# Layer 0 of a four-layer backbone: the backward recurrence over the first half of the tokens runs inside the second half's MLP, one chunk every three units

## The chip, the cores and the metric

The kernel runs as one program on all 8 cores of one Trainium2 chip. Each core works on its own 2048 tokens and no core sends anything to another. The metric is the device time in microseconds (us) of the slowest core. In a core, TensorE (PE) multiplies matrices into PSUM, VectorE (DVE) and ScalarE (ACT) do the elementwise work, GpSimd (POOL) issues the loads of the weight stream, and SyncE (SP) issues all other DMAs. Each of the five runs its own list of instructions strictly in the order in which it is written, and waits on semaphores.

## The reference

Four layers. Layers 0 and 3 mix tokens with a gated linear recurrence (RG-LRU), layer 1 with a short convolution, layer 2 with pooling. Cut to layer 0:

```python
gate, rec = jnp.split(h @ w_in, 2, axis=-1)
xc = depthwise_conv(rec, conv_w, 2, 1) + conv_b
# for each direction, forward and backward in time:
r, ig = sigmoid(blockdiag(xc, w_a) + b_a), sigmoid(blockdiag(xc, w_x) + b_x)
a = exp(-8 * r * softplus(-lam));  u = sqrt(1 - a*a) * (ig * xc)
h_t = a_t * h_(t-1) + u_t                      # a scan over the tokens
out = (gelu(gate) * (h_f + h_b)) @ w_out
x = layer_norm(ALPHA * x + g1 * out)           # mixer residual
f = square(relu((x*(1+sc2)+sh2) @ w1 + b1)) @ w2 + b2
x = layer_norm(ALPHA * x + g2 * f)             # MLP residual
```

Every layer also needs a modulation vector: `silu(c) @ w_mod`, 48 tiles of 128 outputs per layer.

## The kernel before

**Tiling.** Channels lie on the 128 partitions, in 8 chunks `c`; tokens lie along the free dimension, in two halves of 1024 (`h` = 0 the first, 1 the second). A PE *unit* is one output tile of 128 channels by 1024 tokens: 16 matmuls of 128x512 for a contraction over 1024 channels, 64 for the second product of the MLP, which contracts over 4096, and 2 for a block-diagonal gate. A unit takes one of four PSUM banks, and waits until the bank's last content has been drained; where the statistics of a layer norm hold banks 2 and 3 (`narrow`), only two banks rotate.

**Layer 0's mixer** (`lru_both`, `lru`, `scans`). For each chunk PE makes `rec` and `gate` (2 units each) and 8 block-diagonal units; ACT drains them (L774 copies `rec`, L781 is the GELU, L804 the tanh), turns the gates into decays (L814 exp, L822 square, L828 square root); DVE convolves (L1117, L1121 x4), caps (L1147), forms `u` (L1154, L1167), scans forward (L1177) and backward (L1180) over all 2048 tokens, adds both (L1193) and multiplies by the GELU (L1196). The mixer keeps its arrays in the place of `x`, which therefore goes to HBM (`xsp`) and comes back.

**Behind the mixer** the order is: `out` (8 units) for half 1, `out` for half 0, then the MLP of half 1 (32 `up` units, ACT's relu L733 and DVE's square L1068 behind each; 8 `down` units), then the MLP of half 0. The layer norm of half 1 (`norm`: statistics by PE L472, 8 subtractions L1035, 8 multiplications L1041 on DVE, 8 modulated copies L692 on ACT) is written between the instructions of `out` of half 0.

**Loads.** `ring_plan` is the order of the weight stream through three slots of 1 MB; POOL issues each load when PE gives a slot back. SP issues everything else in the order in which `sync` lists it, modulation tiles (512 KB each, L938 consumes them on DVE) among them. Layer 1's 48 tiles are spread by `MOD_AT`: 17 in `up` of half 1, 14 in `down` of half 1, 17 in `up` of half 0, the `up` phases through two buffers.

Of the kernel before, what the change touches and what calls it, by code (L numbers as in the profile page):

```python
# [216 lines left out]
def build():  # L217
# [82 lines left out]
    def zb_of(h, mo):  # L300
        return H[2 * (mo % 4)][:, half(h)]

    def zs_of(h, mo):
        return H[2 * (mo % 4) + 1][:, half(h)]

    class Pass:


        def __init__(self, l, j, halves, dirs, rp, xc, xcb_, sq, sets):
            self.l, self.j, self.halves, self.dirs = l, j, halves, dirs  # L310
            self.W = HT * len(halves)
            self.n = self.W // 256
            self.RP, self.XC, self.XCB = f32(rp, self.n * 260), f32(xc, self.W), b16(xcb_, self.W)
            self.SQ = [f32(a, self.W) for a in sq]
            self.U = [[f32(a, self.W) for a in s[0:2]] for s in sets]
            self.A = [[f32(a, self.W) for a in s[2:4]] for s in sets]

    XB = [X_LO + c * 8192 + 4096 for c in range(C)]
    L3B = HID_LO + 16384
    PASS = [  # L320
        Pass(0, 0, (0, 1), (0, 1), REST + 16384 - 8320 - 4096, EXT_LO, REST + 16384 - 4096, (REST + 16384, REST + 24576),
             [[X_LO + (4 * s + i) * 8192 for i in range(4)] for s in range(2)]),
        Pass(3, 1, (1,), (1,), L3B + 8192, XB[0], XB[1], (L3B, L3B + 4096),
             [[REST + (4 * s + i) * 4096 for i in range(4)] for s in range(2)]),
        Pass(3, 1, (0,), (0, 1), L3B + 8192, XB[0], XB[1], (L3B, L3B + 4096),
             [[REST + (4 * s + i) * 4096 for i in range(4)] for s in range(2)]),
    ]
# [1374 lines left out]
```

## Time and profile before

| | |
|---|---|
| median of 3 runs | 3034.26 us (3032.16 to 3049.0) |
| span of the profiled execution, slowest core (core 5) | 3011.1 us |
| spans of the other cores | 2985.2 to 3008.1 us |
| PE busy on core 5 | 2334.4 us (78%) |
| DVE busy | 1571.4 us (52%) |
| ACT busy | 1271.5 us (42%) |

The profiled execution has no device time of its own beside its span; the median of the runs lies 23.2 us above the span, and what a change adds to the span or takes from it is taken to add to the time or take from it. On core 5 layer 0's mixer ends at 407 us, and the first `up` unit of the MLP at 494 us.

### The profile page before, as it was taken

The page shows a single profiled execution, that of the slowest core. Times are in us where ns is not written, and L with a number is a line of the kernel's source. Part 1 is how long each engine was busy: PE and PEld are TensorE (multiplying, and loading weights), DVE is VectorE, ACT ScalarE, POOL GpSimd, SP SyncE. Part 2 cuts the span into 40 slices and gives each one's busy share as a digit, 9 for nine tenths or more (in the row PEclk, how much of TensorE's full clock was granted, in tenths as well). Part 3 has the DMA queues.
Part 4 walks back from the last instruction along what each step waited for, and adds up shares of the span by engine and source line. Part 5 has one row for each costly group of instructions (what it writes and reads, how often), then busy time and mean ns, then how long its engine had stood idle before and what let it go on. Part 6 is the DMA issues. An engine that isn't in the chain of part 4 may idle for free.

```text
span 3011.1 us, 28123 instructions; the slowest of 8 cores (2985.2 to 3011.1 us)
## 1 busy us (share of the span) xinstructions
PE 2334.4 (78%) x10288; PEld 1018.6 (34%) x10288; DVE 1571.4 (52%) x1766; ACT 1271.5 (42%) x1137; POOL 74.3 (2%) x144
## 2 busy tenths in 40 slices
PE   0645469999999998999999215999998344547995
PEld 0212123444444443444444102444443111212442
DVE  5799976523511855632520786622610776874203
ACT  2677735522323324641322326612321566865312
POOL 0000000000000000000000000000000000000000
PEclk9877768899999999999999658999999667778997
DMA  9510283766844322656653101756743000122332
GB/s 278 168 28 0 38 268 59 187 122 138 172 79 70 56 43 42 133 127 146 159 121 71 28 0 29 172 128 140 169 90 70 9 19 0 28 44 51 74 71 71
DMA packets 52455, 278.68 MB, mean 93 GB/s; under 512 B 5472, under 2 KB 5600, under 8 KB 31456
## 3 DMA queue, kind: packets, MB, share of 16 engines
q0 software_dynamic: 20160, 145.79, 27.9%
q1 hardware_dynamic: 32160, 131.09, 13.0%
q8 instruction: 85, 1.39, 0.2%
q14 instruction: 50, 0.41, 0.0%
HBM read 410.00 MB, written 12.65 MB: 140 GB/s over the span
## 4 chain that ended last, share of the span: by engine, by line
PE 64%; DVE 15%; issue 8%; ACT 8%; DMA 2%; SPq 1%; DVEq 0%; ACTq 0%; POOLq 0%
PE ps L460 62%; PE ps L472 3%; DVE arena L1121 2%; DVE arena L1035 1%; DVE arena L1167 1%; ACT arena L692 1%; DVE arena L1180 1%; DMA arena<-xT 1%; DVE arena L1177 1%; DVE arena L1041 1%; DVE arena L1367 1%; SPq L1496 1%; DMA arena<-wmodT 1%; DVE arena L1154 1%; DVE arena L1357 1%
## 5 line engine op out<-in xcount | busy, mean ns | idle before, releaser
L460 PE MATMUL ps<-arena 128*128 128x512 bf16 x9760 | 2239.4, 392 | 514.8 <-ACT arena L790 300.1
L460 PEld LDWEIGHTS ps<-arena 128*128 128x128 bf16 x9760 | 972.2, 100 | 1764.1 <-issue 737.2
L670 ACT ACTIVATE arena<-arena 128x1024 bf16<-128x1024 f32 x112 | 118.1, 1055 | 840.9 <-DVE arena L1020 840.8
L1020 DVE SCALAR_TENSOR_TENSOR arena<-ps,arena 128x1024 f32<-128x1024 f32 x112 | 143.4, 1282 | 569.5 <-PE ps L460 569.3
L938 DVE SCALAR_TENSOR_TENSOR arena<-arena 128x1024 f32<-128x1024 f32 x192 | 232.7, 1221 | 332.5 <-DMA arena<-wmodT 332.3
L733 ACT ACTIVATE arena<-ps,arena 128x1024 bf16<-128x1024 f32 x224 | 248.6, 1111 | 360.5 <-PE ps L460 360.5
L1068 DVE TENSOR_TENSOR arena<-arena 128x1024 bf16<-128x1024 bf16 x224 | 153.8, 690 | 297.3 <-ACT arena L733 297.2
L472 PE MATMUL ps<-arena 128*128 128x512 bf16 x448 | 125.4, 406 | 123.0 <-ACT arena L671 113.7
L1121 DVE SCALAR_TENSOR_TENSOR arena<-arena 128x1024 f32<-128x1024 f32 (+1 forms) x96 | 157.3, 1639 | 8.1
L1491 POOL DMA_DIRECT2D arena<-wstream x137 | 72.3, 528 | 2846.9 <-PE ps L460 2682.4
L692 ACT ACTIVATE arena<-arena 128x1024 bf16<-128x1024 f32 x88 | 104.7, 1231 | 68.4 <-DVE arena L1041 68.4
L1041 DVE TENSOR_TENSOR arena<-arena 128x1024 f32<-128x1024 f32 x112 | 132.8, 1216 | 0.0
L704 ACT ACTIVATE arena<-arena 128x1024 f32<-128x1024 f32 x104 | 125.8, 1230 | 16.0 <-DVE arena L1041 16.0
L1035 DVE TENSOR_TENSOR arena<-arena 128x1024 f32<-128x1024 f32 x112 | 132.3, 1217 | 0.0
L804 ACT ACTIVATE arena<-ps,arena 128x1024 f32<-128x1024 f32 x112 | 115.2, 1123 | 20.1 <-PE ps L460 20.0
L671 ACT ACTIVATE arena<-arena 128x1024 bf16<-128x1024 f32 x112 | 116.5, 1040 | 0.0
L472 PEld LDWEIGHTS ps<-arena 128*128 128x128 bf16 x448 | 44.1, 101 | 187.6 <-issue 148.7
L1180 DVE TENSOR_TENSOR_SCAN arena<-arena 128x2048 f32<-128x2048 f32 (+2 forms) x24 | 73.4, 3060 | 2.6 <-DVE arena L1167 0.2
L1154 DVE SCALAR_TENSOR_TENSOR arena<-arena 128x1024 f32<-128x1024 f32 (+1 forms) x40 | 64.5, 1646 | 12.8 <-ACT arena L804 12.8
L1167 DVE TENSOR_TENSOR arena<-arena 128x1024 f32<-128x1024 f32 (+1 forms) x40 | 65.8, 1644 | 6.2 <-ACT arena L828 6.2
L774 ACT ACTIVATE arena<-ps 128x1024 f32<-128x1024 f32 x32 | 32.8, 1026 | 78.0 <-PE ps L460 78.0
L814 ACT ACTIVATE arena<-arena 128x1024 f32<-128x1024 f32 (+1 forms) x40 | 61.5, 1576 | 0.3
(123 smaller groups left out, 871.7 us busy)
## 6 DMA issues: line engine op xcount, KB each, us to landing
arena<-wstream POOLq DMA_DIRECT2D x137, 1024.0 KB, 9.5
arena<-wmodT SPq DMA_DIRECT2D x148, 512.0 KB, 6.9
arena<-wmodT SPq DMA_DIRECT2D x11, 2048.0 KB, 20.1
arena<-xT SPq DMA_DIRECT2D x8, 1024.0 KB, 27.8
xsp<-arena SPq DMA_DIRECT2D x8, 1024.0 KB, 27.1
arena<-xsp SPq DMA_DIRECT2D x8, 1024.0 KB, 9.9
yT<-arena SPq DMA_DIRECT2D x8, 512.0 KB, 3.9
arena<-wgates POOLq DMA_DIRECT2D x2, 1024.0 KB, 12.5
```

Of the source, the lines that this page charges most:

```text
L460: ins = e.matmul(PS[p][:, b], lhsT=ws[i], rhs=xs[i][:, b], start=(i == 0), stop=(i == n - 1))
L472: ins = e.matmul(PS[p][:, b], lhsT=ONESM, rhs=src[:, b], start=(mo == 0), stop=(mo == 7))
L670: e.activation(out=zb_of(h, mo), in_=xa, func=AF.Copy)
L692: e.activation(out=H[c][:, half(h)], in_=X[c][:, half(h)], func=AF.Identity, bias=der(l, 'gb1' if first else 'gb2', c), scale=der(l, 'ga1' ...
L704: e.activation(out=xa, in_=xa, func=AF.Identity, bias=der(l, 'xb1', c) if first else V('lnb', ln * 8 + c), scale=V('lng', ln * 8 + c)).the ...
L733: e.activation(out=HID[j], in_=PS[bank['up', l, h, j]], func=AF.Relu, bias=V('b1', l * 32 + j)).then_inc(*relu.up((l, h, j)))
L938: e.scalar_tensor_tensor(out=wm, in0=wm, scalar=1.0, in1=SB, op0=ALU.mult, op1=ALU.mult, accum_out=MODL[l][:, n:n + 1]).then_inc(*modp.up( ...
L1020: e.scalar_tensor_tensor(out=xa, in0=PS[bank[key]], scalar=der(l, 'z1s' if first else 'z2s', mo), in1=xa, op0=ALU.mult, op1=ALU.add).then_ ...
L1035: e.tensor_tensor(out=xa, in0=xa, in1=MEAN, op=ALU.subtract).then_inc(*xn.up((ln, h, c, 0)))
L1041: e.tensor_tensor(out=xa, in0=xa, in1=RSTD, op=ALU.mult).then_inc(*xn.up((ln, h, c)))
L1068: e.tensor_tensor(out=HID[j], in0=HID[j], in1=HID[j], op=ALU.mult).then_inc(*hid.up((l, h, j)))
L1121: e.scalar_tensor_tensor(out=xc3, in0=rp3[:, :, k:k + 256], scalar=w, in1=xc3, op0=ALU.mult, op1=ALU.add).then_inc(*conv.up((q, c, k)))
```

## The change

Layer 0's pass now runs the forward direction over both halves and the backward direction over half 1 only. The state of the backward scan at the border goes to `HBT`. For half 0, the convolved `xc` (f32), its bf16 copy, the forward state and the GELU are written to HBM in every chunk (`xcsp`, `xbsp`, `hfsp`, `ggsp`), and the backward direction of half 0 becomes a second generator, `rest`, of 8 chunks: two block-diagonal units on PE (`rest_blocks`), tanh, tanh, exp, square, square root on ACT, and drive, cap, `u`, scan, add, multiply on DVE. `REST_PE`, `REST_ACT` and `REST_DVE` place these in the second half's `out` and `up`: chunk 0 in `out`, chunk c from `up` unit 3c-2 on. The order on PE becomes mixer, `out` half 1, `up` half 1, `out` half 0, `down` half 1, `up` and `down` half 0; so the layer norm of half 1 stands between `out` and `up` with no unit in between, the statistics flushed ahead of it. `lru_w_out` is loaded twice. `x` and `h` are stored by halves, and only half 0 of `x` goes to HBM. Modulation tiles 16 to 19 move from the start of the mixer into its chunks, and layer 1's 34 tiles that stood in the two `up` phases all go to `up` of half 0, with three buffers.

```diff
+    REST_PE = {('out', 1): 0, **{('up', 3 * c - 2): c for c in range(1, C)}}
+    REST_ACT = {('out', 1): 2, ('out', 2): 2, ('up', 0): 1}
+    REST_DVE = {('out', 6): 1, ('out', 7): 1, ('up', 1): 2}
+    for _c in range(1, C):
+        _j = 3 * _c - 2
+        REST_ACT.update({('up', _j): 3 if _c > 1 else 2, ('up', _j + 1): 2, ('up', _j + 3): 1})
+        REST_DVE.update({('up', _j + 1): 3, ('up', _j + 2): 1, ('up', _j + 3): 2})
...
+        def rest_blocks(at):
...
+            for t in (1, 0):
...
+                unit(('bd', 3, 2 + t, c, 0), [BDW[:, (t * 8 + c) * P:(t * 8 + c + 1) * P]], [PASS[3].XCB],
+                     (gate, (3, 2 + t, c, 0)), [xb_in.at(c)])
...
+        def layer0():
+            lru_both(0, take('bd'), lambda: None)
+            out_first(1)
+            flush()
+            up(0, 1, lambda j: rest_blocks(('up', j)))
+            out_first(0)
+            down(0, 1)
+            up(0, 0)
+            down(0, 0)
...
+        def rest_in(c):
+            p = PASS[3]
+            if c:
+                e.wait_ge(*uin.at((3, c - 1, 1, 0)))
...
+            e.wait_ge(*xc_away.at(c))
+            e.dma_start(out=p.XC, in_=xcsp[rows(c), :]).then_inc(*xc_in.up(c))
+            if c:
+                e.wait_ge(*mm.at(('bd', 3, 2, c - 1, 0)))
+            e.wait_ge(*xb_away.at(c))
+            e.dma_start(out=p.XCB, in_=xbsp[rows(c), :]).then_inc(*xb_in.up(c))
+            if c:
+                e.wait_ge(*yrec.at((0, c - 1, 's', 0)))
...
+            e.dma_start(out=HFB, in_=hfsp[rows(c), :]).then_inc(*hf_in.up(c))
+            if c:
+                e.wait_ge(*yrec.at((0, c - 1, 0)))
...
+            e.dma_start(out=GGB, in_=ggsp[rows(c), :]).then_inc(*gg_in.up(c))
```

**One chunk of the mixer on DVE.** Before, from the caps of a chunk to its last product, every operation but the last taps is 2048 wide:

```order
L1147 TENSOR_SCALAR arena<-arena 128x2048 [waits decay] x2
L1121 SCALAR_TENSOR_TENSOR arena<-arena 128x2048 [waits conv] x2
L1164 TENSOR_SCALAR arena<-arena 128x7
L1167 TENSOR_TENSOR arena<-arena 128x2048 [waits root]
L1177 SCALAR_TENSOR_TENSOR arena<-arena 128x2048 [waits edge,uin]
L1188 COPY arena<-arena 128x4 [waits scan]
L1164 TENSOR_SCALAR arena<-arena 128x7
L1167 TENSOR_TENSOR arena<-arena 128x2048 [waits root]
L1180 SCALAR_TENSOR_TENSOR arena<-arena 128x2048 [waits edge,uin]
L1188 COPY arena<-arena 128x4 [waits scan]
L1193 TENSOR_TENSOR arena<-arena 128x2048
L1196 TENSOR_TENSOR arena<-arena 128x2048 [waits yrec,gelu]
```

Now, the same stretch of the change:

```order
L1389 TENSOR_SCALAR arena<-arena 128x2048 [waits decay]
L1389 TENSOR_SCALAR arena<-arena 128x1024 [waits decay]
L1363 SCALAR_TENSOR_TENSOR arena<-arena 128x2048 [waits conv] x2
L1407 TENSOR_SCALAR arena<-arena 128x7
L1410 TENSOR_TENSOR arena<-arena 128x2048 [waits root]
L1420 SCALAR_TENSOR_TENSOR arena<-arena 128x2048 [waits edge,uin]
L1433 COPY arena<-arena 128x4 [waits scan]
L1407 TENSOR_SCALAR arena<-arena 128x3
L1410 TENSOR_TENSOR arena<-arena 128x1024 [waits root]
L1423 SCALAR_TENSOR_TENSOR arena<-arena 128x1024 [waits edge,uin]
L1430 COPY arena<-arena 128x1 [waits scan]
L1439 TENSOR_TENSOR arena<-arena 128x1024
```

The second cap, the second direction's product and scan, and the sum are 1024 wide; the product by the GELU behind them and the second drive at the chunk's start are too.

**DVE in `up` of half 1.** L1329 is the MLP's square, L1109 a modulation tile. Units 2 to 5 read now:

```order
L1329 TENSOR_TENSOR arena<-arena 128x1024 [waits relu]
L1297 COPY arena<-arena 128x4 [waits scan]
L1300 TENSOR_TENSOR arena<-arena 128x1024 [waits ready,hf_in]
L1304 TENSOR_TENSOR arena<-arena 128x1024 [waits yrec,gg_in]
L1278 SCALAR_TENSOR_TENSOR arena<-arena 128x1024 [waits gate,xc_in]
L1109 SCALAR_TENSOR_TENSOR arena<-arena 128x1024 [waits md_in14]
L1329 TENSOR_TENSOR arena<-arena 128x1024 [waits relu]
L1282 TENSOR_SCALAR arena<-arena 128x1024 [waits decay]
L1284 TENSOR_SCALAR arena<-arena 128x4
L1109 SCALAR_TENSOR_TENSOR arena<-arena 128x1024 [waits md_in15]
```

Behind the square of unit 3c-1 stand the sum (L1300) and product (L1304) of chunk c-1 and the drive (L1278) of chunk c; before, a step of half 0's norm (L1035) and a modulation tile stood there.

**SP in the same phase.** The reloads of two chunks, in the order in which SP issues them:

```order
L1772 DMA arena<-xcsp 128x1024 [waits uin,xc_away]
L1776 DMA arena<-xbsp 128x1024 [waits mm,xb_away]
L1782 DMA arena<-hfsp 128x1024 [waits yrec,hf_away0]
L1786 DMA arena<-ggsp 128x1024 [waits yrec,gg_away]
L1772 DMA arena<-xcsp 128x1024 [waits uin,xc_away]
L1776 DMA arena<-xbsp 128x1024 [waits mm,xb_away]
L1782 DMA arena<-hfsp 128x1024 [waits yrec,hf_away1]
L1786 DMA arena<-ggsp 128x1024 [waits yrec,gg_away]
```

**PE in the same phase**, with the bank numbers (ps0 to ps3), from the two block units of chunk 2 (2 matmuls each, ahead of `up` unit 4) over units 4 to 6 (16 each) to the first of chunk 3:

```order
L517 MATMUL ps1<-arena 128x512 [waits ring_in1,relu,xb_in]
L517 MATMUL ps1<-arena 128x512
L517 MATMUL ps2<-arena 128x512 [waits mean]
L517 MATMUL ps2<-arena 128x512
L517 MATMUL ps3<-arena 128x512 [waits var]
L517 MATMUL ps3<-arena 128x512 x15
L517 MATMUL ps0<-arena 128x512 [waits relu]
L517 MATMUL ps0<-arena 128x512 x15
L517 MATMUL ps1<-arena 128x512 [waits gate]
L517 MATMUL ps1<-arena 128x512 x15
L517 MATMUL ps2<-arena 128x512 [waits gate,xb_in]
```

Before, the `up` units of this phase followed one another with no other unit between them. `xb_in` is the landing of L1776.

## Rows read from the trace of the kernel before

**Rows 1.** Profile page of core 5: head, queue line, end chain by engine

```profile
span 3011.1 us, 28123 instructions; the slowest of 8 cores (2985.2 to 3011.1 us)
...
q1 hardware_dynamic: 32160, 131.09, 13.0%
...
PE 64%; DVE 15%; issue 8%; ACT 8%; DMA 2%; SPq 1%; DVEq 0%; ACTq 0%; POOLq 0%
```

**Rows 2.** Two cores of one die: span, mean granted clock

```profile
core 5: 3011.1 us, clock 0.890
core 6: 2985.2 us, clock 0.899
```

**Rows 3.** Windows of core 5: us, then busy us of PE, PEld, DVE, ACT, POOL, clock

```profile
225.00:300.00 75.00, 39.50 (x162) 16.17 (x161) 72.17 (x43) 58.40 (x45) 0.00 (x0) 0.77 0.00 0
...
420.00:440.00 20.00, 20.00 (x77) 8.27 (x76) 13.36 (x19) 6.96 (x8) 0.00 (x0) 0.81 0.83 260
```

**Rows 4.** A window of core 6, same columns

```profile
420.00:440.00 20.00, 19.00 (x89) 8.47 (x88) 15.78 (x24) 9.41 (x10) 0.00 (x0) 1.00 0.89 295
```

**Rows 5.** DVE timeline, core 5: start, duration, operation; chunks 4 and 8

```profile
229.40 4.48 DVE L1154 SCALAR_TENSOR_TENSOR arena<-arena 128x2048 f32<-128x2048 f32 x2
...
378.98 4.49 DVE L1154 SCALAR_TENSOR_TENSOR arena<-arena 128x2048 f32<-128x2048 f32 x2
...
404.76 2.29 DVE L1196 TENSOR_TENSOR arena<-arena 128x2048 bf16<-128x2048 bf16 x1 [0.17 <-DVE arena L1193]
```

**Rows 6.** DVE by form, core 5, 80 to 410 us: count, busy us, mean ns

```profile
L1167 DVE TENSOR_TENSOR arena<-arena 128x2048 f32<-128x2048 f32 x16 | 36.5, 2284 | 2.2 <-ACT arena L828 2.2
...
L1180 DVE TENSOR_TENSOR_SCAN arena<-arena 128x2048 f32<-128x2048 f32 x8 | 35.9, 4483 | 0.8
L1147 DVE TENSOR_SCALAR arena<-arena 128x2048 f32<-128x2048 f32 x16 | 18.8, 1220 | 0.0
```

**Rows 7.** DVE by form in layer 3, core 5, 2300 to 2700 us

```profile
L1167 DVE TENSOR_TENSOR arena<-arena 128x1024 f32<-128x1024 f32 x24 | 29.2, 1218 | 4.1 <-ACT arena L828 4.1
...
L1180 DVE TENSOR_TENSOR_SCAN arena<-arena 128x1024 f32<-128x1024 f32 x8 | 18.8, 2350 | 0.9 <-DVE arena L1167 0.2
```

**Rows 8.** ACT timeline of core 5 in the mixer

```profile
253.27 8.15 ACT L804 ACTIVATE arena<-ps,arena 128x1024 f32<-128x1024 f32 x8 [1.25 <-PE ps L460]
```

**Rows 9.** DVE timeline of core 5, start of the mixer

```profile
89.22 0.23 DVE L1134 TENSOR_SCALAR arena<-arena 128x14 f32<-128x14 f32 x1 [9.19 <-ACT arena L774]
...
117.72 0.23 DVE L1134 TENSOR_SCALAR arena<-arena 128x14 f32<-128x14 f32 x1 [6.86 <-ACT arena L774]
```

**Rows 10.** PE timeline of core 5, `out` and `up` behind the mixer

```profile
407.20 5.35 PE L460 MATMUL ps<-arena 128*128 128x512 bf16 x18 [26.98 <-DVE arena L1196]
...
443.45 1.22 PE L472 MATMUL ps<-arena 128*128 128x512 bf16 x4
...
493.75 1.23 PE L472 MATMUL ps<-arena 128*128 128x512 bf16 x4
```

**Rows 11.** PE timeline of core 6, layer 3's `out` and `up`

```profile
2665.21 6.85 PE L460 MATMUL ps<-arena 128*128 128x512 bf16 x18 [17.20 <-DVE arena L1196]
...
2694.34 3.62 PE L460 MATMUL ps<-arena 128*128 128x512 bf16 x16
...
2719.79 6.28 PE L460 MATMUL ps<-arena 128*128 128x512 bf16 x12 [16.20 <-ACT arena L692]
...
2727.71 42.46 PE L460 MATMUL ps<-arena 128*128 128x512 bf16 x196 [0.54 <-ACT arena L692]
```

**Rows 12.** Timeline of core 6, end of layer 3's first `up` unit

```profile
2731.85 1.11 ACT L733 ACTIVATE arena<-ps,arena 128x1024 bf16<-128x1024 f32 x1 [2.34 <-PE ps L460]
...
2733.07 0.69 DVE L1068 TENSOR_TENSOR arena<-arena 128x1024 bf16<-128x1024 bf16 x1 [2.76 <-ACT arena L733]
```

**Rows 13.** SP's modulation tiles, 512 KB each, core 5: issue to landing

```profile
DMA to landing us min/median/max: 3.3/6.9/29.3
```

**Rows 14.** Modulation tiles on DVE (L938) beside `up` of half 1, core 5

```profile
529.00:606.00 77.00, 20.89 (x34) 0.89 0.76 181
```

More of the change, by code:

```diff
@@ L311, in __init__ @@
             self.W = HT * len(halves)
             self.n = self.W // 256
[L313 to L318, printed above, removed]
+            if rp is not None:
+                self.RP = f32(rp, self.n * 260)
@@ L319, in build, with part @@
+        def part(self, h):
+            return half(self.halves.index(h))
+    XB = [X_LO + 32768 + c * 4096 for c in range(C)]
     L3B = HID_LO + 16384
     PASS = [
[L321 to L324, printed above, removed]
@@ L483, in h_cols @@
         def h_cols(h):
-            return [H[kc][:, half(h)] for kc in range(C)]
+            return H[h]
         def h_need(ln, h):
@@ L517, in out_proj, with up @@
                 flush()
+        def up(l, h, before=lambda j: None):
+            for q in range(8):
+                g = take('k8', 'mlp_w1', l)
+                for jj in range(4):
+                    j = q * 4 + jj
+                    before(j)
+                    if q == 0:
+                        narrow[0] = 1
+                    unit(('up', l, h, j), w8(g, jj), h_cols(h), (relu, (l, h, j)), h_need(2 * l, h))
+                    flush()
+                give(g, ('up', l, h, q * 4 + 3))
@@ L530, in mlp @@
[L530 to L538 removed]
+                up(l, h)
@@ L588, in lru_both @@
             give(gg, ('gate', q, 7, last))
-            give(gb, ('bd', q, 2, 7, last))
+            give(gb, ('bd', q, 2, 7, PASS[q].over[1][-1]))
         def mini_rec(i, g):
@@ L664, in squares @@
         def squares(ln, h, mo):
-            xa = X[mo][:, half(h)]
+            xa = X[h][mo]
             e.wait_ge(*z.at((ln, h, mo)))
@@ new lines, in layer0 @@
+        def layer0():
+            e.wait_ge(*pos.at((7, 1)))
+            conv_a(0, 0)
+            conv_b(0, 0)
+            drive(0, 0)
+            late = late_mods()
+            lru(0, lambda: next(late, None))
+            run_out(late)
+            mod_sum(0, 16, 24)
+            derive_branch(0)
+            later = rest()
+            for mo in range(C):
+                z_add(0, 1, mo)
+                first_tile(24 + 2 * mo)
+                first_tile(25 + 2 * mo)
+                if mo == 7:
+                    mod_sum(0, 24, 40)
+                    derive_h(0)
+                steps(later, REST_DVE.get(('out', mo), 0))
+            run_out(norm(0, 1))
+            for j in range(NJ):
+                e.wait_ge(*relu.at((0, 1, j)))
+                e.tensor_tensor(out=HID[j], in0=HID[j], in1=HID[j], op=ALU.mult).then_inc(*hid.up((0, 1, j)))
+                steps(later, REST_DVE.get(('up', j), 0))
+                if j < 8:
+                    first_tile(40 + j)
+                if j == 7:
+                    mod_sum(0, 40, 48)
+                    derive_x(0)
+            run_out(later)
+            for mo in range(C):
+                z_add(0, 0, mo)
+            second = norm(0, 0)
+            for mo in range(C):
+                z_add(1, 1, mo)
+                steps(second, (9, 4, 4, 0, 0, 0, 0, 0)[mo])
+                mods_in(1, ('w2', 1, mo))
+            run_out(second)
+            return last_half(0, norm(1, 1))
```

518 lines of the change are left out of this document (366 added, 152 removed).

## The prediction

> **What bounds the kernel now.** I read the cores first, then the end chain, windows of layer 0, and the timelines around its phase borders. The cores differ little: core 5, the slowest, has a span of 3011.1 us, core 6 of the same die 2985.2 [rows 1, 2]. The end chain lies on PE for 64% and on DVE for 15% [rows 1], so the question is which of the two sets the end in each stage that changes. In the mixer it is DVE: in 75 us it is busy for 72, ACT for 58, PE for 40 [rows 3]. From drive to drive (L1154) four chunks take 149.6 us, 37.4 each, and the last chunk ends at 407.05, 28.1 behind its drive [rows 5]. Behind the mixer it is PE: in the window at 420 it is busy all the time [rows 3], and it is also the engine on which a later phase begins.
>
> On core 5 that window has a granted clock of 0.81, on core 6 of 1.00 [rows 3, 4]; that is most of what lies between their spans.
>
> **The mixer, a gain.** A 2048-wide product takes 2.28 us, a 1024-wide one 1.22; the scans take 4.48 and 2.35 [rows 6, 7]. In each chunk four products or drives shrink (-4.3), one scan (-2.1) and one cap of 1.22 by an estimated half (-0.5): -6.9 us, a period of 30.5. Over eight chunks that is -55, less the first drive's 1.1, which I count at the front: -54. ACT stays below it: 29 per chunk now [rows 3], of which two tanh go (1.0 each [rows 8]) and a quarter of its wide operations. At the front DVE waits 9.2 and 6.9 us for ACT's copies in the first two chunks [rows 9]. Two tanh less ahead of the second (-2), four modulation tiles less (1.23 each [rows 14], -4.9) and the half drive (-1.1) give -8; at worst nothing, as all of it may lie in the waits. The four tiles return in the chunks, +4. Mixer together: -58. The stores of four arrays go out on SP's queue, which DVE does not wait for within a period: a buffer is written again a chunk later at the earliest, and DMA was idle there (share 0.00 [rows 3]). If that cover failed it would cost some of the -54 back; it is a rival below.
>
> **The layer norm without cover, a loss.** Before, from the start of `out` (407.20) to the end of the first `up` unit (493.75) PE needs 86.6 us for 16 `out` units and one `up` unit; eight `out` units take 36.3, of which seven are whole, so 5.2 each with their statistics [rows 10]. Now `up` comes straight behind half 1's `out`. Layer 3 has this very pattern: its last `out` unit ends at 2697.96, and the first `up` unit ends with the second matmul of the row at 2727.71, at 2728.1; between them PE idles 16.2 us at a stretch [rows 11]. That is 30.2. So 36.3 + 30.2 + 8 x 5.2 for half 0's `out` later = 108.1, less 86.6: +22. It could be 17 if the 0.81 clock does not reach the second eight, 27 if the norm comes late. The DVE and ACT operations of deferred chunk 0 (tanh in `out` 1 and 2, root and table load before the first relu) and the first `up` units on two banks: +3, from nothing to 6.
>
> **Block units.** 16 units of two matmuls leave the mixer, where PE has room, for the PE-bound phase: 32 x 0.22 us (42.46/196 [rows 11]) = +7; 8.6 at the slower clock.
>
> **The reload, the term that decides.** PE's block units of chunk c need `xb_in`, the landing of L1776. SP issues it behind L1772, which waits for the drive (L1278) of chunk c-1, the last reader of the buffer. DVE makes that drive behind the square of `up` unit 3c-4, after the sum and product of chunk c-2; PE asks ahead of unit 3c-2. So there is one unit, 3.5 us (16 x 0.217 [rows 11]), between the end of unit 3c-4 and PE's need. Count from that end: the square begins 1.2 us after the relu and takes 0.7 [rows 12]. DVE is late for it: behind the previous square stand u-product and scan, 1.2 + 2.35 [rows 7], so 1.9 + 3.6 - 3.5 = 2.0 in place of 1.2, 0.8 late. Then sum, product and drive, 3 x 1.2, and 0.2 that the product waits for the sum [rows 5]. The drive ends at 6.6. From issue to landing 512 KB take 3.3 us at least and 6.9 in the median [rows 13]; I take the middle, 5.1, as ring loads run beside it. The 256 KB of L1776 come behind L1772's 512: q1 moved 131.09 MB in 13.0% of the span, 3.0 us per MB [rows 1], so +0.8. Landing at 12.5, need at 3.5: PE waits 9.0. After waiting, layer 3's first 18 matmuls took 6.85 us, 0.38 each, in place of 0.22, the lower clock level, 2.9 lost [rows 11]; after a shorter wait I take 2.3. So 11.3 per chunk, for chunks 2 to 7 (chunk 0 comes in `out`, chunk 1 is covered by the norm): +68. Bounds: landing in 3.3 and no clock loss gives 7.2, +43; landing in 6.9 and the full 2.9 gives 13.7, +82. Queued behind the waiting block unit on PE are all later `up` units, and for them wait ACT's relu and DVE's square, so nobody catches up; the three units between two reloads have no slack to give it back, since PE bounds the phase.
>
> The trace gives 3.3 us as the shortest landing of 512 KB, and the Trainium skill, "DMA: Bandwidth & Descriptors", section "Anatomy of one DMA — SWDGE (gpsimd) path", has about 2.0 us fixed plus bytes over 436 GB/s, measured on the other issuing path. By that page 768 KB would be down in 3.8 us, the wait 6.9 and the whole sum about +33 (3067). It changes no sign.
>
> **Modulation tiles.** 34 tiles go to `up` of half 0 through three buffers. 17 tiles took 77 us beside `up` of half 1 with two buffers [rows 14], 4.5 each; two buffers' pace would need 154 for 34, three, by proportion, 103, and 28 units take 28 x 3.5 = 98. +3, from nothing to 10: `relu` of the last units waits for a buffer in `HID`. `up` of half 1 is rid of 17 tiles, DVE time that lay under PE.
>
> **Sum.** -58 + 22 + 3 + 7 + 68 + 3 = +45. The span 3011.1 becomes 3056; the median stands 23.2 above the span, so 3079. Its own range, from the bounds of reload and tiles: 3051 to 3100.
>
> **Rivals.**
> - *PE never waits for the reload* (the other side): landing always within the unit, or DVE's chain shorter. Sum -23: 3011. It decides from a loss of 3.8 us per chunk down (23/6). Against it: even a landing at the shortest seen leaves 7.2. For it: only that my order of DVE and SP may be read wrongly. 0.13.
> - *It waits about half* (4 to 5 us a chunk): 3034 to 3041, no change to speak of. 0.10.
> - *The mixer saves only half of it*, bound by the loop cap, ACT's root, product, or by a store: -31, sum +72, 3106. ACT's 58 of 75 [rows 3] speaks against it. 0.07.
> - *The 0.81 clock goes away on cores 4 and 5*, since PE now pauses in `up` every three units. Core 6 is 26 us shorter than core 5 [rows 2]; some 23 of it would go, as another core is then the slowest, a little above core 6: +45 - 23 = +22, 3056. The phase before had no pauses on core 5 and 1 us of 20 on core 6 [rows 3, 4]. 0.10. The Trainium skill, "TensorE: Matmul & The Clock Gate", section "Seeing it yourself", tells of a peak-current limiter that takes a whole die to 13/16 under dense matmuls on several of its cores; core 6 at 1.00 beside core 5 at 0.81 does not fit the word whole, the level of 0.81 does.
> - *As summed*: 0.60.
>
> **How the numbers follow.** 0.5% is 15 us, about what a measurement can tell from no change: 3019 to 3049. Faster is the first rival and a sliver, 0.14; same is the second, 0.10; the rest slower, 0.76. The range reaches from 3025 (within the second rival, leaving the first out) to 3110 (the third in): it leaves out 0.15 to 0.2.
>
> **What would show it.** Drive to drive 30.5 us in the mixer, its end near 349. PE idle for about 20 to 25 us between `out` and `up` of half 1. In that `up`, six waits of PE of about 9 us released by the load of `arena<-xbsp`, and slow matmuls behind each. In `up` of half 0, at most single waits for `arena<-wmodT`. What would make it wrong: waits under 4 us there; a mixer period near 34; a clock of 1.00 all through on all cores.

## The result and the profile after

The changed kernel took 3132.78 us (median), the kernel before 3035.46 in the same set: 1.0316 times, interval 1.0287 to 1.0344, so 97 us slower. The forecast was 3079 with a range of 3025 to 3110: the right sign, half the size. Two repeats in later sets gave 1.0370 (1.0316 to 1.0424) and 1.0352 (1.0333 to 1.0372). In some executions of either kernel one die has a lower granted clock and takes some per cent longer; ratios and single times below are of the others.

The page's head, queue and chain lines answer to [rows 1]:

```profile
span 3131.2 us, 28682 instructions; the slowest of 8 cores (3088.0 to 3131.2 us)
...
q1 hardware_dynamic: 42864, 147.87, 13.9%
...
PE 63%; DVE 12%; ACT 9%; issue 8%; DMA 5%; SPq 2%; DVEq 0%; ACTq 0%
```

The end chain has 5% on DMAs where it had 2%. Next the cores, for [rows 2]:

```profile
core 0: 3088.0 us, clock 0.885
core 5: 3131.2 us, clock 0.867
```

The profiled execution took 3132.56 us with a span of 3131.2. With 1.4 us between the two here, the 23.2 us between span and median of before were hardly overhead: its profiled execution seems to have been a short one. That changes nothing in the forecast, which adds the sum to the median, but it does in how two spans are compared: core 5 is 120.1 us longer, core 0 (2992.8 before) 95.2, and the timed difference is 97.

DVE in the mixer, core 5, for [rows 5, 9] (start, duration, operation; L1396 is the drive, L1442 the last product, L1109 a modulation tile). First the first drive (L1154) of before, then the changed kernel:

```profile
106.36 4.49 DVE L1154 SCALAR_TENSOR_TENSOR arena<-arena 128x2048 f32<-128x2048 f32 x2 [0.90 <-ACT arena L804]
```

```profile
105.83 3.43 DVE L1396 SCALAR_TENSOR_TENSOR arena<-arena 128x2048 f32<-128x2048 f32 x2 [5.49 <-ACT arena L977]
...
177.75 1.22 DVE L1109 SCALAR_TENSOR_TENSOR arena<-arena 128x1024 f32<-128x1024 f32 x1 [5.00 <-DMA arena<-wmodT]
...
216.85 3.42 DVE L1396 SCALAR_TENSOR_TENSOR arena<-arena 128x2048 f32<-128x2048 f32 x2
...
341.17 3.42 DVE L1396 SCALAR_TENSOR_TENSOR arena<-arena 128x2048 f32<-128x2048 f32 x2
...
362.47 1.22 DVE L1442 TENSOR_TENSOR arena<-arena 128x1024 bf16<-128x1024 bf16 x1 [0.17 <-DVE arena L1439]
```

Four chunks from 216.85 to 341.17 take 124.3 us, 31.1 each, where 30.5 was forecast. The mixer ends at 363.7 and not at 349.

PE from the end of the mixer to the first `down` of half 0, core 5, for [rows 10, 11]:

```profile
377.39 1.86 PE L517 MATMUL ps<-arena 128*128 128x512 bf16 x4 [12.54 <-DMA arena<-xbsp]
381.04 6.35 PE L517 MATMUL ps<-arena 128*128 128x512 bf16 x16 [1.78 <-ACT arena L874]
...
436.01 5.45 PE L517 MATMUL ps<-arena 128*128 128x512 bf16 x10 [16.04 <-ACT arena L792]
...
443.96 1.02 PE L517 MATMUL ps<-arena 128*128 128x512 bf16 x4 [0.54 <-ACT arena L792]
...
476.16 12.66 PE L517 MATMUL ps<-arena 128*128 128x512 bf16 x52 [13.37 <-DMA arena<-xbsp]
498.34 13.51 PE L517 MATMUL ps<-arena 128*128 128x512 bf16 x52 [9.52 <-DMA arena<-xbsp]
522.72 13.26 PE L517 MATMUL ps<-arena 128*128 128x512 bf16 x52 [10.88 <-DMA arena<-xbsp]
545.79 13.67 PE L517 MATMUL ps<-arena 128*128 128x512 bf16 x52 [9.80 <-DMA arena<-xbsp]
572.86 13.79 PE L517 MATMUL ps<-arena 128*128 128x512 bf16 x52 [13.40 <-DMA arena<-xbsp]
596.10 59.53 PE L517 MATMUL ps<-arena 128*128 128x512 bf16 x244 [9.45 <-DMA arena<-xbsp]
...
681.78 1.03 PE L529 MATMUL ps<-arena 128*128 128x512 bf16 x4
...
815.29 1.87 PE L529 MATMUL ps<-arena 128*128 128x512 bf16 x4 [10.44 <-ACT arena L770]
...
962.51 1.03 PE L529 MATMUL ps<-arena 128*128 128x512 bf16 x4
```

The six waits for the bf16 copy are there, 66.4 us in all. The other two waits, of 12.54 and 10.44 us, are not in the forecast. The two marks of before that the ledger below needs, the first statistics of each `down`:

```profile
643.89 1.03 PE L472 MATMUL ps<-arena 128*128 128x512 bf16 x4
...
872.88 1.03 PE L472 MATMUL ps<-arena 128*128 128x512 bf16 x4
```

One period between two waits, all engines (L1300 sum, L1304 product, L1278 drive, then SP's two loads):

```profile
535.51 1.23 DVE L1300 TENSOR_TENSOR arena<-arena 128x1024 f32<-128x1024 f32 x1 [0.17 <-DVE arena L1297]
536.91 1.23 DVE L1304 TENSOR_TENSOR arena<-arena 128x1024 bf16<-128x1024 bf16 x1 [0.17 <-DVE arena L1300]
538.05 1.22 DVE L1278 SCALAR_TENSOR_TENSOR arena<-arena 128x1024 f32<-128x1024 f32 x1
...
539.40 0.32 SPq L1772 DMA_DIRECT2D arena<-xcsp  x1
539.87 1.53 SPq L1776 DMA_DIRECT2D arena<-xbsp  x1
```

PE's units 3c-4 and 3c-3 had ended at 536.0; it goes on at 545.79, 5.9 us behind the issue of L1776. The links and their order are those of the prediction. The 5.9 us of this one are those that it had for the landing, but over the six they go from 4.5 to 9.4, as e3 below takes up.

**The ledger, core 5.** Where `down` begins is its first statistics less two `down` units (128 x 0.216 us = 27.7): 616.2 and 845.2 before. After, half 1's begins at 682.6, behind the last statistics of `out`, and half 0's at 934.9. `up` of half 1 ends 7.2 us (two `out` units of 16 matmuls and a wait of 0.26) ahead of 655.9, at 648.7. The last column is the difference on core 0, counted in the same way.

| stage | before | after | difference | forecast | core 0 |
|---|---|---|---|---|---|
| end of the mixer | 407.1 | 363.7 | -43 | -58 | -48 |
| from there to PE's run of `out` | 0 | 17.3 | +17 | 0 | +17 |
| `out`, norm, `up` unit 0, and eight `out` units | 86.6 | 63.4 + 33.9 | +11 | +22 | +13 |
| other `up` units of half 1 | 122.5 | 204.3 | +82 | +78 | +88 |
| `down` half 1, `up` half 0 | 229.0 | 252.3 | +23 | +3 | +22 |
| sum at `down` of half 0 | | | +90 | +45 | +93 |

Behind that place core 0 adds 2.6 us, core 5 30: there core 5's clock is below 1 in long dense stretches, as in this window, of before and then of after (columns as in [rows 3]):

```profile
1350.00:1500.00 150.00, 149.09 (x692) 67.43 (x691) 61.84 (x81) 34.47 (x33) 5.28 (x10) 1.00 0.63 149
```

```profile
1350.00:1500.00 150.00, 150.00 (x677) 67.08 (x676) 52.74 (x73) 49.26 (x46) 5.81 (x11) 0.97 0.56 133
```

### The profile page after: what moved, and what is told of

The parts are those of the page before. It is cut to its first block, busy times and chain, and to the rows that moved or that the text cites. A ratio compares the mean times of both kernels' runs of the same rounds, so it can differ in the third digit from the quotient of the medians.

```text
span 3131.2 us, 28682 instructions; the slowest of 8 cores (3088.0 to 3131.2 us)
## 1 busy us (share of the span) xinstructions
PE 2391.7 (76%) x10288; PEld 1030.4 (33%) x10288; DVE 1580.1 (50%) x1838; ACT 1305.7 (42%) x1194; POOL 76.6 (2%) x147
## 4 chain that ended last, share of the span: by engine, by line
PE 63%; DVE 12%; ACT 9%; issue 8%; DMA 5%; SPq 2%; DVEq 0%; ACTq 0%
PE ps L517 61%; PE ps L529 2%; DMA arena<-wmodT 2%; DVE arena L1363 2%; DMA arena<-xbsp 2%; DVE arena L1209 1%; ACT arena L792 1%; DVE arena L1612 1%; DVE arena L1215 1%; SPq L1738 1%; ACT arena L999 1%; ACT arena L960 1%; DMA arena<-xT 1%; DVE arena L1194 1%; SPq L1810 1%
## 5 line engine op out<-in xcount | busy, mean ns | idle before, releaser
L517 PE MATMUL ps<-arena 128*128 128x512 bf16 x9760 | 2297.5, 399 | 565.3 <-ACT arena L960 268.0
L517 PEld LDWEIGHTS ps<-arena 128*128 128x128 bf16 x9760 | 985.0, 102 | 1861.0 <-issue 926.5
L1194 DVE SCALAR_TENSOR_TENSOR arena<-ps,arena 128x1024 f32<-128x1024 f32 x112 | 143.4, 1282 | 598.9 <-PE ps L517 598.9
L831 ACT ACTIVATE arena<-ps,arena 128x1024 bf16<-128x1024 f32 x192 | 213.5, 1112 | 358.7 <-PE ps L517 358.7
L1109 DVE SCALAR_TENSOR_TENSOR arena<-arena 128x1024 f32<-128x1024 f32 x192 | 232.5, 1220 | 255.8 <-DMA arena<-wmodT 255.8
L529 PE MATMUL ps<-arena 128*128 128x512 bf16 x448 | 123.2, 400 | 135.2 <-ACT arena L770 127.9
L1363 DVE SCALAR_TENSOR_TENSOR arena<-arena 128x1024 f32<-128x1024 f32 (+1 forms) x96 | 157.3, 1638 | 8.1
L529 PEld LDWEIGHTS ps<-arena 128*128 128x128 bf16 x448 | 43.2, 100 | 199.3 <-issue 157.0
L977 ACT ACTIVATE arena<-ps,arena 128x1024 f32<-128x1024 f32 x96 | 99.1, 1119 | 20.1 <-PE ps L517 20.0
L1329 DVE TENSOR_TENSOR arena<-arena 128x1024 bf16<-128x1024 bf16 x32 | 21.9, 686 | 112.4 <-ACT arena L908 112.2
L1396 DVE SCALAR_TENSOR_TENSOR arena<-arena 128x1024 f32<-128x1024 f32 (+1 forms) x40 | 56.0, 1434 | 17.1 <-ACT arena L977 17.1
L1410 DVE TENSOR_TENSOR arena<-arena 128x1024 f32<-128x1024 f32 (+1 forms) x40 | 57.3, 1432 | 6.8 <-ACT arena L999 6.8
L1423 DVE TENSOR_TENSOR_SCAN arena<-arena 128x1024 f32<-128x1024 f32 (+1 forms) x24 | 56.4, 2349 | 2.9 <-DVE arena L1410 0.6
```

The lines of the kernel that those rows point to most:

```text
L517: ins = e.matmul(PS[p][:, b], lhsT=ws[i], rhs=xs[i][:, b], start=(i == 0), stop=(i == n - 1))
L529: ins = e.matmul(PS[p][:, b], lhsT=ONESM, rhs=src[:, b], start=(mo == 0), stop=(mo == 7))
L831: e.activation(out=HID[j], in_=PS[bank['up', l, h, j]], func=AF.Relu, bias=V('b1', l * 32 + j)).then_inc(*relu.up((l, h, j)))
L1109: e.scalar_tensor_tensor(out=wm, in0=wm, scalar=1.0, in1=SB, op0=ALU.mult, op1=ALU.mult, accum_out=MODL[l][:, n:n + 1]).then_inc(*modp.up( ...
L1194: e.scalar_tensor_tensor(out=xa, in0=PS[bank[key]], scalar=der(l, 'z1s' if first else 'z2s', mo), in1=xa, op0=ALU.mult, op1=ALU.add).then_ ...
L1363: e.scalar_tensor_tensor(out=xc3, in0=rp3[:, :, k:k + 256], scalar=w, in1=xc3, op0=ALU.mult, op1=ALU.add).then_inc(*conv.up((q, c, k)))
```

## The experiments

Fifteen runs in four sets, two of them the changed kernel again, each set on another chip (e1 to e4, e5 to e8, e9 to e12, e13 to e15), with runs of the kernel before. Each ratio is to the kernel before on the same chip; where no interval was formed, the times stand with it and the ratio is called about. Edits are to the changed kernel, but for e9, and are cut to the lines that matter.

**e1: the bf16 copy loaded as soon as its buffer is free.**

```diff
-            if c:
-                e.wait_ge(*mm.at(('bd', 3, 2, c - 1, 0)))
-            e.wait_ge(*xb_away.at(c))
-            e.dma_start(out=p.XCB, in_=xbsp[rows(c), :]).then_inc(*xb_in.up(c))
+            for k in (0,) if c == 0 else (1, 2) if c == 1 else (c + 1,) if c < 7 else ():
+                if k:
+                    e.wait_ge(*mm.at(('bd', 3, 2, k - 1, 0)))
+                e.wait_ge(*xb_away.at(k))
+                e.dma_start(out=p.XCB, in_=xbsp[rows(k), :]).then_inc(*xb_in.up(k))
```

> Only SP's order is changed: the load of the bf16 copy for deferred chunk c (2 to 7) is issued as soon as PE has read that of chunk c-1, ahead of the load of the forward state, and no longer behind the f32 load that waits for DVE's drive. Theory A (the waits of PE for this load are the loss of the phase): the six waits of 9.5 to 13.4 us, 66 us in all, and the slow matmuls behind them go; the kernel comes 66 to 75 us below the changed one, at about +25 us over before, ratio 1.008. Rival B (the deferred chunk's chain on ACT and DVE is what needs the time, and the load only ends it last): the waits turn into waits of PE for a PSUM bank or for ACT's tanh, and less than 25 us are gained, ratio above 1.02.

It took 3063.0 and 3069.3 us against 2997 to 3004 of before, about 1.022. The changed kernel did not run in this set; beside its 3098 to 3105 us in the sets of e5 and e13 (but for one run of 3131) that is some 37 us gained, where 66 to 75 were expected. The six waits for the load are gone, and another stands in the place of each, 3.9 to 6.2 us. One of them, core 0 (L889 root, L874 tanh):

```profile
552.79 0.68 DVE L1282 TENSOR_SCALAR arena<-arena 128x1024 f32<-128x1024 f32 x1
...
553.55 1.28 ACT L889 ACT_TABLE_LOAD   x1 [2.92 <-DVE arena L1282]
554.85 1.06 ACT L889 ACTIVATE arena<-arena 128x1024 f32<-128x1024 f32 x1
555.92 1.28 ACT L874 ACT_TABLE_LOAD   x1
557.22 2.12 ACT L874 ACTIVATE arena<-ps,arena 128x1024 f32<-128x1024 f32 x2
558.47 1.87 PE L517 MATMUL ps<-arena 128*128 128x512 bf16 x4 [3.89 <-ACT arena L874]
```

ACT's root waits for DVE's cap (L1282), which stands behind sum, product and drive; then come two table loads, of 1.28 us each, and the tanh that frees a bank. The load ended last, but a second chain was close behind it. Each theory was half right: the load was the larger part, more than the rival's 25 us, but the waits turned into waits for ACT's tanh, as the rival had it, and the ratio is the rival's.

**e2: chunk 0's two loads ahead of tiles 29 to 32 in SP's list** (`rest_x` is the part of `rest_in` that loads both copies, `rest_h` the rest):

```diff
+        rest_x(0)
         e.wait_ge(*mm.at(('bd', 0, 2, 7, 1)))
         first_mod(29)
...
-        rest_in(0)
+        rest_h(0)
```

**e3: every four units:**

```diff
-    REST_PE = {('out', 1): 0, **{('up', 3 * c - 2): c for c in range(1, C)}}
+    REST_PE = {('out', 1): 0, **{('up', 4 * c - 3): c for c in range(1, C)}}
...
-        _j = 3 * _c - 2
-        REST_ACT.update({('up', _j): 3 if _c > 1 else 2, ('up', _j + 1): 2, ('up', _j + 3): 1})
+        _j = 4 * _c - 3
+        REST_ACT.update({('up', _j): 2, ('up', _j + 1): 2, ('up', _j + 3): 1})
...
-    REST_DVE['up', 23] = 2
+    REST_DVE['up', 29] = 2
```

**e4: tiles ahead of the norm steps in `down`:**

```diff
-                steps(second, (9, 4, 4, 0, 0, 0, 0, 0)[mo])
                 mods_in(1, ('w2', 1, mo))
+                steps(second, (9, 4, 4, 0, 0, 0, 0, 0)[mo])
```

> Only SP's order: the two loads of deferred chunk 0 stand ahead of modulation tiles 29 to 32, which wait for the last chunk of the mixer, and no longer behind them. Theory A (the 12.5 us wait of PE in the first out units is the queueing of these loads behind tiles whose wait ends at about 359 us): the wait shrinks to at most 3 us and the kernel gains 10 to 17 us on the changed one, ratio near 1.028. Rival B (the loads are slow because of the traffic, or the gain is lost behind the uncovered norm): under 4 us gained, ratio near 1.031.

> Deferred chunk c begins at up unit 4c-3 and not 3c-2; all else stands. Theory A (fixed chain of sum, product, drive and landing against the units between): one unit more gives each load 3.45 us, so the six waits fall from 66 us to about 45, and the kernel gains 15 to 21 us less whatever the last chunk, now 6 units later, costs in front of out of half 0 (up to 8); ratio 1.026 to 1.029. Rival B (the landing stretches with what else is loading): waits unchanged, ratio 1.031 or above.

> In down of half 1 DVE takes the two modulation tiles of a unit ahead of the norm steps of half 0 and not behind them; 14 tiles in a row, each waiting about 6 to 7 us for its load, then start some 15 us earlier. Theory A (the z-add of the last down unit stands behind a tile whose load is late, which gives 10 us of PE idle ahead of up of half 0): that idle goes, 8 to 11 us gained, ratio near 1.028. Rival B (relu of unit 28 waits for the 34 tiles of up of half 0 in any case, 7 us now): what is gained ahead is given back there, that wait grows from 7 to some 17 us, and the time stays within 3 us.

Measured 1.0331 (1.0313 to 1.0349), 1.0308 (1.0279 to 1.0337) and 1.0309 (1.0289 to 1.0330). The changed kernel's three ratios go from 1.0316 to 1.0370 and none is of this set, so the times alone prove none of the three gains, and the traces have to speak. e2: the wait for chunk 0's copy, 10.2 to 13.6 us in the eight cores of after, fell to 3.6 to 8.2; at most 3 had been expected. e4: the wait ahead of `up` of half 0 fell from 9 to 11 us in the eight cores of after to 1.6 to 3.9, and the rival is not borne out in six cores of eight, as relu 28 (the drain of `up` unit 28 of half 0, which the rival had waiting 17 us) stayed at 6 to 7 there; it had 14 to 15 in the other two. Core 0 of e2 and core 0 of e4:

```profile
366.43 1.87 PE L517 MATMUL ps<-arena 128*128 128x512 bf16 x4 [4.00 <-DMA arena<-xbsp]
```

```profile
806.97 1.02 PE L529 MATMUL ps<-arena 128*128 128x512 bf16 x4 [1.94 <-ACT arena L770]
```

e3: the six waits together fell from 65.6 to 67.0 us (the eight cores of after) to 53.6 to 58.5, about 11 less in place of 20. Its landings of L1776 say why, beside those of after:

```profile
DMA to landing us min/median/max: 8.4/9.2/14.3
```

```profile
DMA to landing us min/median/max: 4.4/7.0/14.3
```

The first is e3's (its slowest core, 7), the second that of after (core 5). Four `up` units are also the period of the 1 MB weight load, so in e3 every one of the six reloads meets one: POOL issues it at 566.99, SP the copy at 570.62, and PE goes on at 579.69 (core 0). In the change (core 5) two of six have a weight load issued 3.4 and 4.6 us ahead; they land 9.4 and 8.3 us behind their issue, and those are the two waits of 13.4. A third, the one shown above, has it 6.8 us ahead (533.08) and lands in 5.9; the other three, with none for 12 us or more, land in 4.5 to 5.5. The rival's mechanism is right and took back half of the unit's worth. The Trainium skill, "DMA: Bandwidth & Descriptors", section "Anatomy of one DMA — SWDGE (gpsimd) path", has a fixed part and bytes over a rate, measured on the other issuing path; for the 768 KB that is an estimate of 3.8 us. The landings here, 4.5 to 5.5 us with no weight load near and 8.3 to 10.1 beside one, are longer, and the measurement decides.

**e5, e6, e7, e8: the changed kernel again; e1 + e3; e1 + e2 + e4; all four and five of layer 1's tiles moved from `up` to `out` of half 0:**

```diff
...
             for mo in range(C):
                 z_add(0, 0, mo)
+                mods_in(1, ('o', 0, mo))
...
```

> The changed kernel itself, unaltered, on the same chip as the next three, so that they can be set against it. Every theory expects 1.03 to 1.034 times the kernel before; the spans of its profile show what the clock of 0.81 on two cores of the first chip added to the first measurement.

> Both the early load of the bf16 copy and one deferred chunk every four units. With the early load alone six waits of 4 to 6 us (27 us in all) stayed, in which PE waits for ACT's tanh: ACT's square root of chunk c-1 stands ahead of relu 3c-2 and waits for a cap that DVE makes behind sum, product and drive. Theory A (that chain of cap, table, root, table, tanh against one period): one unit more, 3.45 us, leaves under 1.5 us in each, and with no relu behind a late cap; 20 us gained on the early load alone, ratio about 1.010. Rival B (every four units puts each period in step with the 1 MB weight load, as it did to the waits of the fourfold spacing alone, 9 to 10 us each): no gain on 1.020.

> The early load of the bf16 copy, chunk 0's loads ahead of tiles 29 to 32, and the tiles of down ahead of the norm, at the spacing of three. Theory A (separate waits of PE add up as far as nothing behind takes them back): 1.020 less 8 us for chunk 0 and nothing for the tiles, since relu 28 takes back what they give: ratio 1.016 to 1.018. Rival B (chunk 0's 8 us are given back too, as the time of that kernel alone, 1.033, looked): 1.020.

> Early load, spacing of four, chunk 0's loads early, tiles ahead of the norm, and five of layer 1's modulation tiles moved from up of half 0 to out of half 0, where a single buffer is free by then, so that relu 28 no longer waits for the last of 34. Theory A: all of the four waits go together: 1.010 less 8 us (chunk 0), 10 (end of down) and 6 (relu 28), so 1.002 within 0.003, which leaves the uncovered norm (22 us) and the block units against the shorter mixer. Rival B (the moved tiles make DVE late in out of half 0, or relu 28 still waits): above 1.007.

Measured on one chip 1.0370 (1.0316 to 1.0424), 1.0176 (1.0158 to 1.0194), 1.0161 (1.0139 to 1.0183) and 1.0116 (1.0085 to 1.0146). e5 lies above the 1.03 to 1.034 expected: against the first set the kernel before is some 38 us shorter in this one, the changed kernel some 30. e7 is as theory A had it, as waits that add up. e6 gained less than expected (1.010): the wait for the tanh turned into one for ACT's relu (L908) behind the same late cap, 0.7 to 3.7 us a time. e8 missed its 1.002: the first tile moved to `out` of half 0 put PE behind it:

```profile
595.55 1.86 PE L530 MATMUL ps<-arena 128*128 128x512 bf16 x4 [10.38 <-ACT arena L771]
```

(core 1; cores 0, 3, 5 and 7 have 10.7 to 12.4.) The z-add, DVE's step that drains a unit of `out` or `down`, stood behind a tile, for whose load DVE waited 12.4 us; SP had issued the eight reloads of `x` just ahead of it. That is e4's fault made anew in another place.

**e9: the kernel before with only the order of the MLP changed.**

```diff
...
+                out_first(1)
+                flush()
+                up0(1)
+                out_first(0)
+                down0(1)
+                up0(0)
+                down0(0)
+                continue
...
```

> The kernel before with only the order of the MLP taken from the change: mixer, out half 1, up half 1, out half 0, down half 1, up and down half 0; nothing is deferred and the modulation tiles stay where they were. (Its out of half 0 reads the hidden array in the place of the mixer's result, which this order overwrites, so that half's values are not the reference's.) Theory A (the norm of half 1 without cover is a loss of its own): PE idles some 20 us between out and up, and the kernel is 20 to 24 us above before, ratio 1.007 to 1.008, with no idle ahead of up of half 0, since the tiles stand ahead of the norm steps. Rival B (half 0's norm, which now lies under down, gives the time back): within 5 us of before.

3033.3 to 3037.1 us against 2996.3 and 3000.1: 36 us, more than the 20 to 24 expected. Core 0, where the norm's wait is the longest that is new:

```profile
469.26 4.42 PE L466 MATMUL ps<-arena 128*128 128x512 bf16 x8 [16.41 <-ACT arena L739]
```

and its span is 18.5 us above that of core 0 before (2992.8, in another set). Slower cores wait besides for relu 30 of `up` of half 1, held by a modulation tile (12.3 us in core 6, 4.9 in core 4), and for the statistics behind it (2.1 and 7.4). So the order costs near 20 us with the norm's wait, and up to 17 more where tile loads are late. Those tiles stand in `up` of half 1 here and not in the change, so the second part is e9's own.

**e10, e11, e12.** e10 is e8 with three tiles (behind units 3, 5, 7) in `out`, ACT's root and DVE's product and scan a unit later, and the mixer's tiles two to a chunk; e11 is the last of these alone (first piece below); e12 has DVE's drive of c ahead of the sum of c-1, and SP's loads in that order (second piece; `add` makes sum and product):

```diff
...
-            lru(0, lambda: next(late, None))
+            calls = iter(range(99))
+            lru(0, lambda: next(late, None) if next(calls) % 2 == 0 else None)
...
+                yield
+                if c:
+                    yield from add(c - 1)
                 e.wait_ge(*decay.at((3, c, 1)))
...
-        for c in range(1, C):
-            rest_in(c)
+        rest_x(1)
+        for c in range(1, C):
+            if c + 1 < C:
+                rest_x(c + 1)
+            rest_h(c)
...
```

> As the kernel with all four mended, and three more: ACT's root and DVE's product and scan of a deferred chunk one unit later, only three tiles in out of half 0 and later in it, and the eight modulation tiles of the mixer two to a chunk and not four. Theory A (its remaining waits are those: 10 us for a tile in out, 17 for relu behind a late root in up, 5 for a tile in the mixer): 25 to 30 us less than 1.0116, so 1.002 to 1.004, a tie with before at best, as the uncovered norm and the block units weigh as much as the shorter mixer. Rival B (waits move on to others): above 1.007.

> The changed kernel with the mixer's tiles 16 to 23 two to a chunk. Theory A (tile 22 waited 5.0 us for its load because that load stands behind the chunk's stores in SP's queue): no wait of DVE for a tile in the mixer, which ends 4 to 6 us earlier. Rival B: another tile waits in its place, the mixer's end within 2 us of that of the change (363.7 on core 5, 362 on others).

> In a deferred chunk DVE makes the drive of chunk c ahead of the sum and product of chunk c-1 and not behind them, and SP loads the two copies of xc ahead of state and GELU. Theory A (the chain sum, product, drive, issue, landing): the load is issued 2.6 us earlier, each of the six waits is 2.6 us shorter (66 to about 50 us in all, clock included), ratio 1.025 to 1.027. Rival B (the landing depends on the traffic more than on the issue, as the spacing of four showed, where one unit more took only 1.3 us off each wait): less than 6 us gained, 1.030 or above.

e10: 3005.6 to 3009.4 us against 2996.3 and 3000.1 of before, about 1.003, as theory A had it. It holds the edits of e1 to e4 and more at once, so it shows what they give together and not what each does. e11: no wait for a tile in the mixer, which ends at 355.0 in core 0 where the change's ended at 361.1 (in the mean of the cores 8 us earlier):

```profile
353.78 1.22 DVE L1443 TENSOR_TENSOR arena<-arena 128x1024 bf16<-128x1024 bf16 x1 [0.17 <-DVE arena L1440]
```

e12: 3082.2 to 3083.8, about 1.028, 16 us under the 3098.6 of e11 on its chip, although e11 has the shorter mixer. The six waits came to 46.4 to 51.3 us over the cores, 18 less where 6 x 2.6 = 16 were expected: here an issue moved by 2.6 us moved the wait by as much or a little more. (The ratio stands above the expected 1.025 to 1.027.)

**e13, e14, e15: the changed kernel; e2 + e4 + e11; e10 with e12's order.**

> The changed kernel itself, once more, as the one to set the next two against on their chip. Every theory expects 1.031 to 1.037 times the kernel before, and in each core six waits for the bf16 copy of 65 to 72 us in all, one wait of about 10.4 us ahead of up of half 0, and one of 6 to 7 us (14 to 20 in a core now and then) at relu 28.

> The three waits outside the deferred chunks together, with the six waits left in: chunk 0's loads ahead of tiles 29 to 32, tiles of down ahead of the norm steps, mixer's tiles two to a chunk. Theory A (each is a term of its own that the sum had missed): 8 + 8 + 7 us, 20 to 25 us below the changed kernel on the same chip, ratio near 1.024. Rival B (given back before the end, by relu 28 or by the slowest core's luck): under 8 us, 1.030 or above.

> The best kernel so far (all waits mended) with DVE's drive ahead of the sum and product as well. Theory A (15 us of waits for ACT's tanh and root behind late caps are left in its up of half 1; the order of the three does not move the cap, which stands behind all of them): at most 3 us gained, 1.002 to 1.004, no faster than before. Rival B (the drive was what is late): 10 us gained, a tie with before or 0.1% below it.

One chip: 1.0352 (1.0333 to 1.0372), 1.0271 (1.0253 to 1.0289), 1.0058 (1.0018 to 1.0098). The three waits around the deferred chunks are worth 24 us of time when mended together, with the six left as they are (64.6 to 68.9 us in the cores of e14). e14's times and e13's are of one chip and their intervals lie apart, so the three terms are shown together; how the 24 us divide among them only the traces say. e15 is no better than e10: eight of its eleven runs lie at 3002 to 3012 us and three at 3043 to 3045, and theory A's 1.002 to 1.004 lies within its interval. With all that mended, the change is still not faster than before.

## Why the prediction was wrong

**Read right.** The stage bounds (DVE in the mixer, PE behind it), the mixer's period (31.1 for 30.5) and the mechanism of the reload: sum, product, drive, issue, landing, in this order, and then slow matmuls. Its size was a little short: the six waits came to 11.1 us in the mean for the 9.0 forecast. SP issued the copy 3.9 to 6.2 us after PE had stopped, where the prediction has 3.1 for the end of the drive, and the two landings beside a weight load took 8.3 and 9.4 for 5.9. The slow matmuls behind cost 1.5 to 2.5 (x52 in 12.66 to 13.79 where 52 x 0.216 is 11.2) for 2.3. That the phase as a whole came to +82 for +78 on core 5 is partly luck: before, core 5 had a granted clock of 0.87 in it, and lost about 10 us by that; core 0, at 1.00 before, shows +88.

**The step that failed: modulation tiles, "+3, from nothing to 10".** The stage measured +23 (+22 on core 0). I looked at `up` of half 0, where the 34 tiles are: PE waits there for relu 28, 6.9 us on core 0, within those bounds:

```profile
921.82 30.43 PE L517 MATMUL ps<-arena 128*128 128x512 bf16 x125 [6.91 <-ACT arena L831]
```

On core 5 it does not wait there at all, but its clock in that stretch is 0.92 for 1.00 before: 624 matmuls take 145.7 us where 0.216 each would be 134.8. So of core 5's +23 some 10.9 are the clock and 10.4 the wait ahead of `up`; of core 0's +22, 6.9 and 9.9 are waits and the rest is slow matmuls. The 10 us ahead of `up`, which all eight cores have, are what I missed, since I did not follow the single buffer of `down` half 1, whose tiles I took as unchanged. Half 0's norm now stands in that phase, ahead of them, so the chain of 14 tiles starts 15 us late and ends behind the last `down` unit, which PE had finished at 790.4. DVE of core 0, after:

```profile
785.93 1.23 DVE L1109 SCALAR_TENSOR_TENSOR arena<-arena 128x1024 f32<-128x1024 f32 x1 [7.80 <-DMA arena<-wmodT]
...
792.11 1.23 DVE L1109 SCALAR_TENSOR_TENSOR arena<-arena 128x1024 f32<-128x1024 f32 x1 [3.74 <-DMA arena<-wmodT]
...
800.34 1.22 DVE L1109 SCALAR_TENSOR_TENSOR arena<-arena 128x1024 f32<-128x1024 f32 x1 [7.00 <-DMA arena<-wmodT]
801.49 1.28 DVE L1194 SCALAR_TENSOR_TENSOR arena<-ps,arena 128x1024 f32<-128x1024 f32 x1
```

DVE stands idle from 793.3 to 800.3, and the z-add (L1194) is written behind the tile. With the tiles ahead of the norm steps (e4) 1.6 to 3.9 us of this wait are left.

**A term left out: chunk 0's reload, +17.** "Chunk 0 comes in `out`" and was counted at nothing. SP issues its loads behind tiles 29 to 32, the last of which waits for the mixer's last chunk. SP of core 5, after (L1748 the tiles):

```profile
357.37 5.17 SPq L1748 DMA_DIRECT2D arena<-wmodT  x8
362.63 0.68 SPq L1772 DMA_DIRECT2D arena<-xcsp  x1
363.40 0.48 SPq L1776 DMA_DIRECT2D arena<-xbsp  x1
```

The copy goes out at 363.4 and lands at 377.4: late, and 14 us on its way behind eight tiles of 512 KB, where the six waited for later took 4.5 to 9.4. I had moved past SP's queue without reading what stood ahead. In e2, with four tiles fewer ahead of it, it goes out only 1.4 to 4.0 us earlier, but lands 8.2 to 11.7 us behind its issue where after has 12.4 to 14.5; the wait is 5.5 to 8.2 us shorter, 8.2 on core 0. So most of what e2 gained is the way beside fewer tiles and not the earlier issue. The rest of the 17 is chunk 0's own two block units and their tanh.

**The mixer, -43 for -58.** The front gave 0.5 us for 8 (first drive at 105.83 for 106.36): DVE waits 5.5 us for ACT's tanh there, so the four tiles had stood under a wait and were free (the lower bound that I named). In the chunks they cost their time, and tile 22 a wait of 5 us more. Its load stands behind the chunk's stores in SP's queue; that this is the reason was not tried by itself, but with two tiles to a chunk (e11) the wait is gone and the mixer ends 6 us earlier on core 0.

**The norm, +11 for +22.** Its wait is as forecast (16.04 us, 30 from `out` to the end of `up` unit 0). The later eight `out` units took 33.9 us and not 41.6: on core 5 the 0.81 clock did not come back in them, its window from 656 to 682 has 1.00. The rival of the clock was half right in this, and lost it again further on (0.92 and 0.97 in the stretches above).

**Where the range failed.** Every term's bounds looked at one engine pair. The miss of +17 was a load on SP behind loads and waits of another stage; about half of the miss of +20 was a chain of loads through one buffer, which DVE reached late because work of another stage had been put ahead of it. None of the rivals held such a one. That the misses did not cancel is seen in the ledger: +15, +17, +4 and +20 against -11 of the norm make the 45 between +45 and +90.

## What to carry to other kernels

When a change adds loads to an in-order queue, read the queue from end to end: what stands ahead of each added load, and what each old load now stands behind. Work with a single buffer and a load per step is a chain of its own; moving anything ahead of its first step moves its last. And when one wait is about to be taken out, work out the next chain before booking the whole of it: here 66 us of waits were worth some 37.

## What the runs showed of the hardware

The same 256 KB load, behind a 512 KB one, landed 4.5 to 5.5 us after its issue with no weight load near, in 5.9 with a 1 MB weight load issued 6.8 us ahead, and in 8.3 to 10.1 with one issued 2.6 to 4.6 us ahead (after, core 5, and the six of e3, core 0); behind eight tile loads it took 14. In e3, in step with the weight stream, every one of the six reloads paid that.

Cores of one die can differ in granted clock over long dense stretches: in the first set core 5 had 0.97 from 1350 to 1500 us and core 6 1.00, with means of 0.867 and 0.878. In later sets the profiled spans of the changed kernel lay within 15 us of each other (e13) and within 45 (e5). Single waits of 14 to 20 us for a tile in one core or another are part of that: in e12 the core with such a wait of 19.8 us is the slowest (3082.5). They are not all of it: e5's slowest core (3130.0 us) waits 5.6 us there and has the lowest clock of the eight, 0.870. What makes a tile late in one core and not in another no run shows.
